# Hybrid encoder layer on eight cores: the latent query path in whole fp32, its rotary products ahead of the last values, and the own tokens' inverse root inside the weight loop

## The edit

Three things are done.

1. `query_up` and `absorb_heads` become single fp32 products on unsplit operands. The splits of `w_q_up`, of the latent query, of the plain result and of the absorbing weights go (ACT L502 and L1185, POOL L380 and L1106, DVE L648, L649 and L734); the plain result is one ACT copy into `sums_home`. The rotary products move ahead of block 8's first values.
2. In the weight loop DVE does `variance` of block 0 after tile 9, its `inverse` after tile 11, and `variance` of block 1 after tile 14; ACT does block 0's square root after tile 10; PE takes block 1's sums after the sixth chunk of `w_kv`. Block 2's low parts and the read-outs of block 1 are put in another order, and block 2's first products wait for each quarter of the activations by itself. In block 8 the latent sum stands between the two halves of the keys, and DVE and ACT take that norm earlier.
3. Head 1's keys go to the upper half of `work_hi` and `work_lo`, which block 7 leaves free; even heads' values go into the latent columns of `wk_hi`, free after block 8's latent products. SP so loads head 0's first 14 value tiles and head 1's keys before the last values are done. The second mask is loaded later, and POOL adds the rotary parts before it splits the queries.

```diff
@@ PE, query_up and absorb_heads
-                op = product(out, [w[:, i, cols(m, P)] for w in up],
-                             [q[:, i, :] for q in (keep["ql_hi"], keep["ql_lo"])], i == 0, i == 1)
+                op = nc.tensor.matmul(out, up[:, i, cols(m, P)], ql_n[:, i, :], start=i == 0, stop=i == 1)
...
-                last = product(out, [w[rows, h // 2, :] for w in absorb], [q[rows, h // 2, :] for q in nq], True, True)
+                last = nc.tensor.matmul(out, keep["absorb_raw"][rows, h // 2, :], p.nq[rows, h // 2, :], start=True, stop=True)
@@ PE, weight loop and blocks
             last = v_part(1, 0, c)
+            if c == KC - 3:
+                sums(1)
         last.then_inc(v_done, 1)
-        sums(1)
...
+                    if n == 2 and i == 0:
+                        pe.wait_ge(x_ready, QTR * n + c // XC + 1)
...
+                if n == LAST and b == 0:
+                    latent_sums(n)
...
             if n == LAST:
-                latent_sums(n)
+                pe.wait_ge(up_landed, 16)
+                pe.wait_ge(q_split, 1)
+                for t in range(2):
+                    for m in (2 * t, 2 * t + 1):
+                        last = query_up(rope_ps[t][:, m % 2, :], 4 + m)
+                    last.then_inc(rope_done, 1)
...
-        pe.wait_ge(up_ready, 1)
-        pe.wait_ge(var_done, ORDER["x", LAST] + 1)
@@ DVE, weight loop
             low_weight(i)
-        for q in range(QTR):
-            low(2, q)
-        variance(("x", 0))
-        variance(("x", 1))
+            if i == KC + 1:
+                variance(("x", 0))
+            if i == KC + 3:
+                inverse(("x", 0), rstd[:, 0, :])
+            if i == KC + 6:
+                variance(("x", 1))
         inverse(("x", 1), rstd[:, 1, :])
         by_token(1)
+        low(2, 0)
         read_latent(1)
+        for q in range(1, QTR):
+            low(2, q)
         for b in range(2):
             read_keys(1, b)
+        read_queries()
         rotary_key(1)
-        inverse(("x", 0), rstd[:, 0, :])
-        read_queries()
@@ DVE, block 8
         read_keys(LAST, 0)
+        variance(("lat", LAST))
         gate_sums(LAST)
+        inverse(("lat", LAST), lat_n[:, :])
         read_keys(LAST, 1)
-        variance(("lat", LAST))
-        inverse(("lat", LAST), lat_n[:, :])
         norm_latent(LAST)
@@ ACT, weight loop
             high_weight(i)
+            if i == KC + 2:
+                deviation(("x", 0))
+        deviation(("x", 1))
         for q in range(QTR):
             high(2, q)
@@ SP, start of fox
+        sp.wait_ge(p.lm_done, LAST)
+        for t in range(2):
+            sp.wait_ge(p.v_stored[t], 16 * (LAST - 1))
+        EARLY = KT // 2 - 1
+        load_first_values(0, slice(0, EARLY), v_front_landed)
+
+        sp.wait_ge(p.v_done, 2 * (LAST - 1))
+        load_keys(1)
+        load_one(1)
...
-        sp.wait_ge(p.v_done, 2 * LAST)
...
-        load_even_values(0, slice(0, FRONT), v_front_landed)
-        load_keys(1)
-        load_one(1)
```

More of the change, by code:

```diff
@@ L106 @@
     nq: Any
-    absorb: Any
     value_part: Any
@@ L205, in project @@
     plain_done, plain_high = sem("plain_done"), sem("plain_high")
[L206 to L211, removed]
+    nq, ql_n = sums_home[:, 0:4, :], sb("ql_n", [P, 2, OWN])
     q_chunk_done, k_done, lm_done, v_done = sem("q_chunk_done"), sem("k_done"), sem("lm_done"), sem("v_done")
@@ L499, in _ @@
             read_values(n, 1)
-        act.wait_ge(up_landed, 16)
-        act.wait_ge(v_done, 2 * (LAST - 1))
-        nc.scalar.activation(up_hi_flat, keep["work_raw"][:, :], ACT.Copy).then_inc(up_high, 1)
         latent_square(LAST)
         gates(LAST)
-        for b in range(2):
-            high_keys(LAST, b)
+        high_keys(LAST, 0)
         deviation(("lat", LAST))
+        high_keys(LAST, 1)
     @block.vector
@@ L731, in _ @@
             rotate(r)
-        for b in range(2):
-            dve.wait_ge(plain_high, b + 1)
-            nc.vector.scalar_tensor_tensor(nq[1][:, cols(b, 2)], by_halves(k_ps[b]), MLA_K ** -0.5,
-                                           nq[0][:, cols(b, 2)].bitcast(F32), ALU.mult, ALU.subtract
-                                           ).then_inc(nq_ready, 1)
     @block.tensor
@@ L813, in _ @@
         for n in range(2, BLOCKS):
-            pe.wait_ge(x_ready, QTR * (n + 1))
+            if n > 2:
+                pe.wait_ge(x_ready, QTR * (n + 1))
             pe.wait_ge(lm_read, n - 1)
@@ L843, in _ @@
                 latent_sums(n)
-        pe.wait_ge(up_ready, 1)
-        pe.wait_ge(var_done, ORDER["x", LAST] + 1)
-        for t in range(2):
-            for m in (2 * t, 2 * t + 1):
-                last = query_up(rope_ps[t][:, m % 2, :], 4 + m)
-            last.then_inc(rope_done, 1)
         pe.wait_ge(k_read, 2 * LAST)
@@ L1045, in _ @@
                          p.k_stage[:, 1, part, :, :]).then_inc(p.k_stored[1], 16)
+        sp.wait_ge(p.gate_done, LAST)
+        sp.dma_start(max_masks[1], io["max_masks"][:, 1, :]).then_inc(masks_landed[1], 16)
         sp.wait_ge(p.v_read, 2 * LAST - 1)
         p.store_values(sp, LAST, 0)
-        sp.wait_ge(p.v_done, 2 * LAST)
-        for t in range(2):
-            sp.wait_ge(p.v_stored[t], 16 * (LAST - 2))
-        FRONT = KT - UNIT
-        load_even_values(0, slice(0, FRONT), v_front_landed)
-        load_keys(1)
-        load_one(1)
+        load_low_keys(1)
         sp.wait_ge(p.v_read, 2 * LAST)
         p.store_values(sp, LAST, 1)
-        load_low_keys(1)
         for t in range(2):
             sp.wait_ge(p.v_stored[t], 16 * LAST)
-        load_even_values(0, slice(FRONT, KT), v_landed[0])
-        sp.wait_ge(abs_done, 2)
-        load_odd_values(1)
+        sp.dma_start(v_first[:, EARLY, :, 0:HD], v_dram[0, :, 2 * EARLY:KT, :]).then_inc(v_landed[0], 16)
+        sp.wait_ge(p.v_done, 2 * LAST)
+        load_second_values(1)
         sp.dma_start(keep["lat_mask"][:, :], io["lat_mask"]).then_inc(lat_mask_landed, 16)
@@ L1099, in rotary_rest @@
             pool.wait_ge(qr_ready, half + 1)
-        low_queries(0)
-        for r in range(2):
-            add_rotary(r)
-        pool.wait_ge(p.rope_added, 2)
-        pool.wait_ge(p.absorb_high, 1)
-        nc.gpsimd.tensor_tensor(absorb[1], keep["absorb_raw"][:, :, :], absorb[0].bitcast(F32), ALU.subtract
-                                ).then_inc(p.absorb_split, 1)
-        pool.wait_ge(p.absorb_split, 1)
-        for r in range(2, 4):
+        pool.wait_ge(p.lm_done, LAST)
+        nc.gpsimd.memset(v_first[:, :, :, HD:], 1.0).then_inc(ones_set, 1)
+        pool.wait_ge(ones_set, 1)
+        pool.wait_ge(p.k_low, 2 * LAST)
+        for r in range(4):
             add_rotary(r)
         pool.wait_ge(p.rope_added, 4)
+        low_queries(0)
         pool.wait_ge(p.v_done, 2 * LAST)
-        nc.gpsimd.memset(v_even[:, :, HD:], 1.0).then_inc(ones_set, 1)
-        pool.wait_ge(ones_set, 1)
         rotary_rest(0)
-        pool.wait_ge(abs_done, 2)
-        nc.gpsimd.memset(v_odd[:, :, :, HD:], 1.0).then_inc(ones_set, 1)
+        nc.gpsimd.memset(v_second[:, :, HD:], 1.0).then_inc(ones_set, 1)
         heads = cols(1, GROUP)
@@ L1281, in _ @@
     def _(pe):
-        def product(out, w, a, start, stop):
-            for k, (i, j) in enumerate(((0, 0), (0, 1), (1, 0))):
-                op = nc.tensor.matmul(out, w[i], a[j], start=start and k == 0, stop=stop and k == 2)
-            return op
         def score_chunk(x):
```

66 lines of the change are left out of this document (23 added, 43 removed).

## The program it belongs to

```python
h = rmsnorm(x) ; p = h @ w_in            # columns: fq, fk, fv, f_logit, q_lat (256), kv_lat (128), k_rope_raw (32)
logcum = cumsum(log_sigmoid(f_logit + b_f))                      # group A: 8 heads of 64, causal
o_fox = softmax(fq fk^T / 8 + logcum_q - logcum_k) fv
cq  = rmsnorm(q_lat) @ w_q_up            # group B: 8 heads, each 64 plain and 32 rotary columns
ckv = rmsnorm(kv_lat) @ w_kv_up          # k_nope, v_mla
o_mla = softmax([plain, rope(cq)] [k_nope, rope(k_rope_raw)]^T / sqrt(96)) v_mla     # by chunks of 64
x = x + concat(o_fox, o_mla) @ w_o
x = x + relu(rmsnorm(x) @ w_ff1)^2 @ w_ff2 ;  out = rmsnorm(x)
```

## Where the time went without the edit

| what | value |
|---|---|
| median of 3 runs | 707.87 us |
| the profiled execution | 706.51 us |
| its slowest core, core 3: span | 704.7 us |
| the other cores: spans | 697.9 to 703.5 us |
| PE busy on core 3 | 666.7 us (95%) |
| DVE, ACT, POOL busy | 501.0, 325.5, 100.3 us |
| granted TensorE clock, core 3, mean | 0.979 |

### One profiled run, no edit

One profiled execution on the slowest core, in us unless ns is written; L12 is line 12 of the kernel. 1 busy time (PEld: TensorE's weight loads), 2 busy tenths in 40 slices (PEclk: granted clock), 3 DMA queues, 4 the chain that ended last, 5 costly groups with the idle time before them and its releaser, 6 DMA issues. The chain is left out here.

```text
span 704.7 us, 10979 instructions; the slowest of 8 cores (697.9 to 704.7 us)
## 1 busy us (share of the span) xinstructions
PE 666.7 (95%) x4254; PEld 579.8 (82%) x4254; DVE 501.0 (71%) x847; ACT 325.5 (46%) x511; POOL 100.3 (14%) x75
## 2 busy tenths in 40 slices
PE   4998999999999997799999989999999999999995
PEld 4886889989899896588888866766889998889994
DVE  5578989999997998376676658858766655555554
ACT  5665143743743475534334333422465444455443
POOL 2224212323323135230000011000000000000001
PEclk9998999999999999789999999999999999999998
DMA  7873423315323406445544140002836666666621
GB/s 181 257 225 95 120 65 90 96 60 155 94 61 95 151 17 168 105 111 118 128 101 92 31 149 1 1 0 64 292 111 229 203 187 199 185 190 191 184 89 60
DMA packets 71092, 87.26 MB, mean 124 GB/s; under 512 B 37368, under 2 KB 55608, under 8 KB 70392
## 3 DMA queue, kind: packets, MB, share of 16 engines
q1 hardware_dynamic: 71041, 86.57, 42.8%
HBM read 72.79 MB, written 13.80 MB: 123 GB/s over the span
## 5 line engine op out<-in xcount | busy, mean ns | idle before, releaser
L248 PE MATMUL psum<-k_work_hi,p_wk_hi 128*128 128x256 f32 (+1 forms) x384 | 110.6, 288 | 1.6 <-DVE p_wk_lo L531 1.4
L248 PE MATMUL psum<-k_work_hi,p_wk_lo 128*128 128x256 f32 (+1 forms) x384 | 107.8, 281 | 0.0
L248 PE MATMUL psum<-k_work_lo,p_wk_hi 128*128 128x256 f32 (+1 forms) x384 | 107.7, 280 | 0.0
L1834 DVE TENSOR_TENSOR c_w_lo<-k_w_raw,c_w_hi 128x1024 fp32r<-128x1024 f32 x48 | 58.5, 1222 | 31.1 <-ACT c_w_hi L1754 31.0
L248 PEld LDWEIGHTS psum<-k_work_hi,p_wk_hi 128*128 128x128 f32 (+1 forms) x384 | 69.3, 181 | 4.3 <-DVE p_wk_lo L531 3.8
L248 PEld LDWEIGHTS psum<-k_work_lo,p_wk_hi 128*128 128x128 f32 (+1 forms) x384 | 69.3, 181 | 0.5
L248 PEld LDWEIGHTS psum<-k_work_hi,p_wk_lo 128*128 128x128 f32 (+1 forms) x384 | 69.4, 181 | 0.0
L248 PE MATMUL psum<-k_value_hi,k_work_hi 128*128 128x512 f32 x128 | 52.7, 412 | 0.5 <-DVE p_sums_home L549 0.5
L248 PE MATMUL psum<-k_value_hi,k_work_lo 128*128 128x512 f32 x128 | 52.0, 406 | 0.0
L1754 ACT ACTIVATE c_w_hi<-k_w_raw 128x1024 fp32r<-128x1024 f32 x48 | 49.0, 1046 | 3.5 <-PEq L1480 3.1
L1948 PE MATMUL psum<-k_work_hi,c_w_hi 128*128 128x256 f32 x176 | 49.3, 280 | 0.5 <-DVE k_work_lo L1839 0.5
(11 more groups left out here) (284 smaller groups left out, 1899.9 us busy)
## 6 DMA issues: line engine op xcount, KB each, us to landing
k_w_raw<-w_ff SPq DMA_DIRECT2D x64, 512.0 KB, 4.4
k_work_raw<-x_t SPq DMA_DIRECT2D x32, 256.0 KB, 4.4
feat<-k_latt SPq DMA_DIRECT2D x32, 256.0 KB, 2.9
v_dram<-p_raw_rest SPq DMA_DIRECT2D x16, 256.0 KB, 3.4
k_w_raw<-w_o SPq DMA_DIRECT2D x8, 512.0 KB, 7.8
p_raw_rest<-w_kv SPq DMA_DIRECT2D x5, 612.0 KB, 5.7
p_wk_hi<-feat SPq DMA_DIRECT2D x4, 512.0 KB
p_wk_lo<-feat SPq DMA_DIRECT2D x4, 512.0 KB, 6.3
```

The costliest lines, as they stand in the source:

```text
L248: op = nc.tensor.matmul(out, w[i], a[j], start=start and k == 0, stop=stop and k == 2, skip_group_check=shared)
L1834: nc.vector.tensor_tensor(w_lo[i % RING], raw[:, i % RAW, :], w_hi[i % RING].bitcast(F32), ALU.subtract).then_inc(w_ready, 1)
```

## A guess before measuring

PE was taken as the bound, nearly always busy outside the weight loop's end and 275 to 305 us. Core 4, slowest, gains 5.5 at the front and 6.7 later: 13.7 off the median 707.87, stated as 694.0, range 689.5 to 702.0.

## Measured

The edit saved 1.2% of the run time.

The changed kernel takes 700.56 us (median of 4 runs, 698.96 to 703.39) against 708.63 for the kernel before, measured beside it: a ratio of 0.9881, interval 0.9855 to 0.9907. Forecast was 694.0, a ratio of 0.980. In two later measurements the ratio was 0.9844 (0.9799 to 0.9889) and 0.9824 (0.9771 to 0.9877). The time is inside the stated range, the gain was forecast too large. Runs in which two or more cores show a mean granted clock under 0.96 are left out of all ratios, except two of the fp32 path alone (711 and 712 us).

The account below looks back on a forecast made before the run.

Parts of the forecast that it names:

- The front, 5.5 us: End of weight loop to block 8: block 2 begins 4.9 us earlier, plus 1.3 from earlier queries; 5.5 taken, bounds 2 to 6.5.
- Tile 12's lateness: Weight loop: block 0's inverse on DVE makes PE start tile 12 2.5 us late, and the loop end 1.3 later.
- a dearer price beside POOL: Weight loop: three two-input DVE steps might each cost 0.47 us more, making tile 12 1.4 later and the front's gain 4.1.
- The query products: Query path on PE: 0.44 us per fp32 product, 7.0 for sixteen against 5.75 split; the extra 1.3 hidden by waits.
- The third chunk's 3.20 us: Start of fox, core 3: PE's 3.20 us wait for DVE's first read goes, as rotary products end earlier, at 265.6.
- Head 1's 2.71 us: Head 1's keys, core 3: PE's 2.71 us wait at 297.27 goes, as their loads stand before the last stores.
- The clock, 4.4 us counted back: PE between 275 and 305 us, mean clock 0.77: with the idle times gone, most of the loss returns, 4.4 us.
- The forecast's 32.4: Interval from block 8's latent sum to head 1's row: 32.4 us on core 3 instead of 42.4, assumed on core 4 too.
- the second rival: Start of fox: PE waits 1.17 us or more for absorbed queries, low clock loses 3.4 us: 697.4, chance 0.14.
- From one core to the slowest: End of the sum: core 4, gaining 6.7 and 5.5 us, ends slowest at 691.0; core 3 at 689.2; doubt 2 us.
- both rivals: Clock falls at tile 12 (697.4 alone, chance 0.14) and PE waits for absorbed queries: 701 together, chance 0.07.
- the slower rival: Query path: fp32 products run at the lower clock, sixteen costing 10.7 us more, the absorbing eight 6.8: 709.9, chance 0.07.

Follow-up runs that it names:

- the fp32 path alone: Changed kernel with weight loop's order, rotary products' place, latent sum's place and head 1's keys as in the kernel before: ratio 0.9938 to the kernel before.
- before_again: The kernel before itself, unchanged, run again for a second profile; its cores' spans there are 704.0 us in the mean.
- front_only: The kernel before with only the edits of the weight loop and blocks 1 and 2: one run counts, 703.17 us, no ratio.
- act_early: Changed kernel with ACT copying the rotary queries once the low parts they overwrite are used, not behind the last values: ratio 0.9802 to the kernel before.

## Afterwards

### Why the forecast came out as it did

- **The front, 5.5 us.** The total held (4.3 to 5.6), but by luck, since its two terms missed in opposite directions. Block 2 begins 2.8 us earlier in the mean of the cores (66.5 to 63.7, `before_again` and `front_only`; 0.8 against the first profile), where 4.9 was forecast. From there to block 8's latent sum another 2.8 go (196.2 to 193.4; 3.4 against the first profile), where the sum had 1.3. (The prediction read that 1.3 as 1.4 a few lines before, and its sum leaves out the 0.45 us of block 1's sums, which now stand inside the loop.) Tile 12's lateness was 0.5 to 3.2 us by core in the first profile, 2.5 forecast. The two-input steps of that inverse, for which the prediction weighed a dearer price beside POOL, ran at 0.42; the price fell due in block 1's inverse instead, where two of them took 1.53 beside POOL:

```profile
54.99 1.29 POOL L338 TENSOR_TENSOR p_sums_home<-p_square 128x512 f32<-128x512 f32 x1 [8.45 <-ACT p_square L383]
57.02 2.73 POOL L338 TENSOR_TENSOR p_sums_home<-p_sums_home,p_square 128x512 f32<-128x512 f32 x2 [0.75 <-ACT p_square L383]
55.03 1.53 DVE L541 TENSOR_TENSOR p_steps<-p_steps 128x256 f32<-128x256 f32 x1
56.59 0.42 DVE L542 TENSOR_TENSOR p_steps<-p_steps,p_sums_home 128x256 f32<-128x256 f32 x1
57.05 1.42 DVE L543 TENSOR_SCALAR p_steps<-p_steps 128x256 f32<-128x256 f32 x1
58.51 1.53 DVE L544 TENSOR_TENSOR p_rstd<-p_steps 128x256 f32<-128x256 f32 x1
```

  (POOL and DVE on core 3, the changed kernel again.) That inverse took 6.8 us there and not the 3.5 of the earlier trace rows. PE's wait at block 2's start, 0.4 to 1.2 us on five cores of that profile, is for DVE's read-out of block 1's latent columns behind it, and not for the low parts that were feared.
- **The query products.** 0.44 us each and 7.1 for sixteen: right.
- **The third chunk's 3.20 us** went, but the step's reason failed: the room came from POOL's and DVE's splits and from POOL's order, not from the rotary products' place, nor from the early sum. That splits leave ACT and POOL was costed at nothing, since they bound nothing; POOL's splits held up DVE beside them.
- **Head 1's 2.71 us** went, and again for another reason than the step names: the late load is in time as well. It was a wait of core 3; in that profile only cores 1 and 7 had one of over 0.25 us too (0.32 and 0.93).
- **The clock, 4.4 us counted back**, is the term that was mis-sized; it is also more than the 4.0 that the prediction itself found as the middle. On the two cores that kept their clock the interval was 38.0. The forecast's 32.4 puts the rotary products right behind the latent sum, where the change has the second half of the keys between them; less these 5.7 us the 38.0 is 32.3. On the six others it was up to 3.4 more. This is the second rival, of 0.14; `act_early` shows its cause.
- **From one core to the slowest.** The interval was the same on every undisturbed core, as assumed. That some core nearly always falls was not, and the slowest of eight then tends to be one that fell. In the first profile core 5 fell at tile 12 and at the absorbed queries, the case of both rivals (701, chance 0.07), and had 0.81 stretches on top. The fp32 products at the low clock, the slower rival, did not occur: the rotary eight ran at full clock.

### What to carry to other kernels

When a change removes several waits in one stretch, the last one left decides, since the clock can fall behind a wait of 1 us and take more than the wait did; forecast the slowest core with one such fall, not the mean. A step that moves work earlier pays only if something was late because of it: ask what DVE was doing in that time, down to single instructions that took four and eight times their usual length beside POOL. A piece of 3.5 us in the tile loop cost about 2 us of waiting at both tiles tried; in four pieces it cost at most 0.8 at a time on six cores, and up to 1.9 on two.

### What was not expected of the hardware

- A granted clock of 0.81 by pairs of cores, for 5 to 15 us at a time with PE busy all the while; 15.1 us of it cost 1.7 us. In a profile of the changed kernel's third measurement cores 2 and 3 have it nearly all the time from 21 to 180 us, and their latent sums come 15 and 12 us later than those of the other six in the mean, which have none.
- A wait of 1.0 us is followed by 0.50 on some cores and not on others (from none to eight of eight in seven kernels).
- DVE's product with a constant and one input from SBUF also took 1.42 instead of 0.29 us beside POOL, not only the two-input steps.
- The absorbing fp32 products of two heads, 64 rows each, start 0.01 us apart and run side by side: four of them are over in 1.14 us, 0.29 each, where one over 128 rows takes 0.44.
